# A written order for the tails of two 'down' phases in a two-layer decoder trunk

### What does this kernel compute?

```python
def rms_norm(x, g):
    y = x * lax.rsqrt(jnp.mean(x * x, axis=-1, keepdims=True) + EPS)
    return y * g

def squared_relu_mlp(x, w1, w2):
    return jnp.square(jax.nn.relu(x @ w1)) @ w2

for i in range(DEPTH):                      # DEPTH = 2, x is 1 x 1024 x 1024, float32
    h = rms_norm(x, norm_mix_pre[i])
    m = chunked_gmlp(h, ...) if i % 2 == 0 else stick_breaking_attention(h, ...)
    x = x + rms_norm(m, norm_mix_post[i])
    h = rms_norm(x, norm_ffn_pre[i])
    f = squared_relu_mlp(h, mlp_w1[i], mlp_w2[i])   # w1 1024 x 4096, w2 4096 x 1024
    x = x + rms_norm(f, norm_ffn_post[i])
return x
```

### What was edited?

In both tails the loop over tiles becomes a list written out by hand, on ACT and on DVE. DVE does its additions (`add`) in the same sequence among themselves, but the other items stand elsewhere between them. The four quarters of the split of step 13's left operand (`split`) follow the addition of (11,3) and are parted by the post-norm of tile 2. In the text below, add(j, tp) belongs to step 10 + j. The transposes of tiles 4 to 7 come one place earlier on TensorE, and the waits between ACT's squares follow the new order by counting. The arithmetic of the reference is untouched.

```diff
--- before.py
+++ after.py
@@ -1251,6 +1251,7 @@
             mlp_up(1, 0)
             mlp_down(0, True)
 
+            transposes(2, 4)
             ready(U_V2)
             for t in range(NT):
 
@@ -1258,8 +1259,8 @@
                     pe.wait_ge(down_acc, DOWN_AT[(STEPS - 1, t)] + 1)
                 pe.wait_ge(hT_done, HB + 2 * t + 2)
                 n_item(DVE_EV, FI_V2 + t, t % 4, 0, t, None, t // 4 * UC, wq, hT2).then_inc(front_psum, 1)
-                if t in (0, 1, 3, 4):
-                    transposes(2, {0: 4, 1: 5, 3: 6, 4: 7}[t])
+                if t in (0, 2, 3):
+                    transposes(2, {0: 5, 2: 6, 3: 7}[t])
             ready(U_V2 + 1)
             for t in range(NT):
                 n_item(DVE_EV, FI_V2 + NT + t, t % 4, 1, t, 3, 0, wq, hT2).then_inc(front_psum, 1)
@@ -1394,8 +1395,11 @@
                 if h:
                     ins.then_inc(unit_hi, 1)
 
+            squares = {"m": 0, "x": 0}
+
             def square_m(b, t):
                 n = NT * (b - 1) + t
+                squares["m"] = n + 1
                 if b == 3:
                     act.wait_ge(dve_evac, FI_O - FI_V2 + O_AT[(3, t)] + 1)
                 elif b == 1:
@@ -1403,20 +1407,20 @@
                 else:
                     act.wait_ge(down_acc, DOWN_N * (b // 2 - 1) + finishes(t)[-1] + 1)
                 wait(act, m_sq, n)
-                act.wait_ge(x_sq, NT * b + max(0, t - 1) if b < 4 else NT * 4)
+                act.wait_ge(x_sq, squares["x"])
                 act.activation(junk[:], acc[:, t, :], ACT.Square, accum_out=ss[:, 0, t:t + 1]).then_inc(m_sq, 1)
                 act.wait_ge(m_sq, n + 1)
                 act.activation(rt[:, 0, t:t + 1], ss[:, 0, t:t + 1], ACT.Sqrt, bias=eps[:, 0:1], scale=1.0 / D).then_inc(m_rt, 1)
 
             def square_x(b, t):
                 n = NT * b + t
+                squares["x"] = n + 1
                 if b:
                     x_new(act, b, t)
                 else:
                     act.wait_ge(x_in[t % 4], 16 * (t // 4 + 1))
                 wait(act, x_sq, n)
-                if b:
-                    act.wait_ge(m_sq, NT * (b - 1) + min(t + 2, NT))
+                wait(act, m_sq, squares["m"])
                 act.activation(junk[:], xt[t % 4][:], ACT.Square, accum_out=ss[:, 1, t:t + 1]).then_inc(x_sq, 1)
                 act.wait_ge(x_sq, n + 1)
                 act.activation(rt[:, 1, t:t + 1], ss[:, 1, t:t + 1], ACT.Sqrt, bias=eps[:, 0:1], scale=1.0 / D).then_inc(x_rt, 1)
@@ -1448,23 +1452,42 @@
 
             def boundary(b):
 
-                for t in range(NT):
-                    if t == 2:
-                        down_take_w(b // 2 - 1, STEPS - 1)
-                        down_take_a(b // 2 - 1, STEPS - 1)
-                    square_m(b, t)
-                    if b < 4:
-                        if t >= 3:
-                            take_hi(b, t - 3)
-                        if t:
-                            square_x(b, t - 1)
-                        if t == 3:
-                            act.wait_ge(down_a_lo, STEPS)
-                            hi(U_V2, 0, wq, stage_q)
-                if b < 4:
-                    square_x(b, NT - 1)
-                    for t in range(NT - 3, NT):
-                        take_hi(b, t)
+                layer, onward = b // 2 - 1, b < 4
+                square_m(b, 0)
+                square_m(b, 1)
+                if onward:
+                    square_x(b, 0)
+                down_take_w(layer, STEPS - 1)
+                if onward:
+                    square_x(b, 1)
+                down_take_a(layer, STEPS - 1)
+                square_m(b, 2)
+                square_m(b, 3)
+                if onward:
+                    take_hi(b, 0)
+                    square_x(b, 2)
+                    square_x(b, 3)
+                    act.wait_ge(down_a_lo, STEPS)
+                    hi(U_V2, 0, wq, stage_q)
+                square_m(b, 4)
+                if onward:
+                    take_hi(b, 1)
+                square_m(b, 5)
+                if onward:
+                    take_hi(b, 2)
+                    square_x(b, 4)
+                    square_x(b, 5)
+                square_m(b, 6)
+                if onward:
+                    take_hi(b, 3)
+                square_m(b, 7)
+                if onward:
+                    take_hi(b, 4)
+                    square_x(b, 6)
+                    take_hi(b, 5)
+                    square_x(b, 7)
+                    take_hi(b, 6)
+                    take_hi(b, 7)
                     act.wait_ge(down_psum, DOWN_N)
                     hi(U_V2 + 1, 1, wq, stage_q)
 
@@ -1873,23 +1896,6 @@
                     quad_split(layer, p, 1)
                 for p, i in QUADS[NT + 10:]:
                     quad_split(layer, p, i)
-
-            def boundary(b, finish):
-
-                for t in range(NT):
-                    finish(t)
-                    if b < 4 and t >= 2:
-                        pre_norm(b, t - 2)
-                    post_norm(b, t)
-                    if b < 4 and t >= 3:
-                        take_lo(b, t - 3)
-                if b < 4:
-                    pre_norm(b, NT - 2)
-                    take_lo(b, NT - 3)
-                    pre_norm(b, NT - 1)
-                    take_lo(b, NT - 2)
-                    take_lo(b, NT - 1)
-
 
             for t in range(NT + 1):
                 if t < NT:
@@ -2168,17 +2174,71 @@
                 for k in range(KU):
                     down_split(layer, STEPS - 2, k)
 
-            def finish_down(layer):
-                def finish(t):
-                    for k in finishes(t):
-                        down_add(layer, *DOWN[k])
-                    if t == 2:
-                        for k in range(KU):
-                            down_split(layer, STEPS - 1, k)
-                return finish
+            def boundary(b):
+
+                layer, onward = b // 2 - 1, b < 4
+
+                def add(j, tp):
+                    down_add(layer, STEPS - 4 + j, tp)
+
+                def split(k):
+                    down_split(layer, STEPS - 1, k)
+
+                def pre_n(t):
+                    if onward:
+                        pre_norm(b, t)
+
+                def lo(t):
+                    if onward:
+                        take_lo(b, t)
+
+                add(0, 0)
+                add(0, 1)
+                add(1, 0)
+                post_norm(b, 0)
+                add(1, 1)
+                post_norm(b, 1)
+                add(0, 2)
+                pre_n(0)
+                add(0, 3)
+                add(1, 2)
+                pre_n(1)
+                add(1, 3)
+                split(0)
+                split(1)
+                post_norm(b, 2)
+                split(2)
+                split(3)
+                add(2, 0)
+                post_norm(b, 3)
+                add(2, 1)
+                lo(0)
+                pre_n(2)
+                add(3, 0)
+                add(3, 1)
+                pre_n(3)
+                post_norm(b, 4)
+                lo(1)
+                add(2, 2)
+                post_norm(b, 5)
+                add(2, 3)
+                lo(2)
+                pre_n(4)
+                add(3, 2)
+                pre_n(5)
+                add(3, 3)
+                post_norm(b, 6)
+                lo(3)
+                post_norm(b, 7)
+                pre_n(6)
+                lo(4)
+                lo(5)
+                pre_n(7)
+                lo(6)
+                lo(7)
 
             mlp(1, 0)
-            boundary(2, finish_down(0))
+            boundary(2)
 
 
             for u in range(D // UC):
@@ -2273,7 +2333,7 @@
                     o_part(u, m).then_inc(dve_evac, 1)
             boundary_up(3, 1, o_finish)
             mlp(3, 1)
-            boundary(4, finish_down(1))
+            boundary(4)
 
 
 
```

### What did one profiled run look like?

One profiled execution on the slowest core, in us unless ns is written; L12 is line 12 of the kernel. 1 busy time (PEld: TensorE's weight loads), 2 busy tenths in 40 slices (PEclk: granted clock), 3 DMA queues, 4 the chain that ended last, 5 costly groups with the idle time before them and its releaser, 6 DMA issues.

```text
span 2613.5 us, 35461 instructions
## 1 busy us (share of the span) xinstructions
PE 2520.7 (96%) x13100; PEld 2141.8 (82%) x13100; DVE 1485.9 (57%) x1959; ACT 1031.2 (39%) x1508; POOL 1115.4 (43%) x718
## 2 busy tenths in 40 slices
PE   7999999997999999999999999999998999999997
PEld 7998888886888887887898877877896888888886
DVE  3215655649655578767511136666257655588775
ACT  5223211225444433334301138878344444443332
POOL 2211221226555547555322214545245555556554
PEclk9999999999999999999999999999999999999999
DMA  5223112132444464444323544544232444564443
GB/s 170 83 95 113 65 49 81 64 103 91 169 150 150 152 239 156 145 161 155 120 97 142 178 138 105 120 97 121 81 113 77 164 154 146 205 213 166 137 162 115
DMA packets 180417, 342.56 MB, mean 131 GB/s; under 512 B 12224, under 2 KB 95168, under 8 KB 178240
## 3 DMA queue, kind: packets, MB, share of 16 engines
q1 hardware_dynamic: 173632, 311.47, 36.7%
q10 hardware_dynamic: 6656, 29.36, 2.8%
HBM read 235.95 MB, written 104.86 MB: 130 GB/s over the span
## 4 chain that ended last, share of the span: by engine, by line
PE 78%; DVE 8%; issue 4%; ACT 4%; DMA 3%; POOL 2%; SPq 0%; DVEq 0%; ACTq 0%; POOLq 0%
PE psum L1185 21%; PE psum L1231 17%; PE psum L1000 13%; PE psum L987 13%; PE psum L1011 4%; PE psum L1321 4%; PE psum L1291 2%; PE psum L1308 2%; DVE stick L2231 1%; PE psum L1104 1%; DMA a_raw<-a_forms 1%; DVE ra_lo L2106 1%; ACT brk L1720 1%; POOL rw_lo L929 1%; ACT psum L1726 1%
## 5 line engine op out<-in xcount | busy, mean ns | idle before, releaser
L1231 PE MATMUL psum<-rw_hi,ra_hi 128*128 128x512 f32 x896 | 352.4, 393 | 18.4 <-DVE acc L2124 14.1
L1231 PE MATMUL psum<-rw_hi,ra_lo 128*128 128x512 f32 x896 | 351.0, 392 | 0.0
L1231 PE MATMUL psum<-rw_lo,ra_hi 128*128 128x512 f32 x896 | 350.8, 392 | 0.0
L832 POOL TENSOR_TENSOR w_lo<-stage,w_hi 128x1024 fp32r<-128x1024 f32 x54 | 129.4, 2417 | 482.9 <-ACT w_hi L1387 482.9
L929 POOL TENSOR_TENSOR rw_lo<-blk,rw_hi 128x512 fp32r<-128x512 f32 x152 | 234.9, 1575 | 181.3 <-ACT rw_hi L1542 181.1
L2106 DVE TENSOR_TENSOR ra_lo<-a_raw,ra_hi 128x512 fp32r<-128x512 f32 x224 | 228.0, 1026 | 24.1 <-ACT ra_hi L1531 24.0
L1531 ACT ACTIVATE ra_hi<-a_raw 128x2048 fp32r<-128x2048 f32 x56 | 107.4, 1917 | 338.9 <-PE psum L1231 215.5
L2231 DVE TENSOR_TENSOR_SCAN stick<-psum,brk 128x128 f32<-128x128 f32 (+7 forms) x128 | 172.5, 1354 | 115.4 <-ACT psum L1726 115.0
L948 POOL TENSOR_TENSOR brk<-brk,stick 128x128 f32<-128x128 f32 (+7 forms) x128 | 153.0, 1206 | 188.0 <-DVE stick L2231 176.1
L1000 PE MATMUL psum<-w_hi,hT_hi 128*128 128x256 f32 x768 | 218.8, 285 | 2.5 <-DVE hT_lo L2238 1.4
L1000 PE MATMUL psum<-w_lo,hT_hi 128*128 128x256 f32 x768 | 217.7, 283 | 0.0
(11 more groups left out here) (233 smaller groups left out, 6424.1 us busy)
## 6 DMA issues: line engine op xcount, KB each, us to landing
a_raw<-a_forms SPq DMA_DIRECT2D x56, 1024.0 KB, 6.0
a_forms<-a_out SPq DMA_DIRECT2D x64, 512.0 KB, 3.1
blk<-mlp_w_in SPq DMA_DIRECT2D x28, 1024.0 KB, 5.4
a_forms<-a_out SPq DMA_DIRECT2D x32, 768.0 KB, 3.3
stage<-a_w_in_in SPq DMA_DIRECT2D x16, 1024.0 KB, 5.5
stage<-mlp_w_in SPq DMA_DIRECT2D x16, 1024.0 KB, 6.0
raw<-mlp_w_in SPq DMA_DIRECT2D x32, 512.0 KB, 5.4
x_res<-xt SPq DMA_DIRECT2D x24, 512.0 KB, 4.8
```

What stands on the lines that cost most here:

```text
L832: pool.tensor_tensor(w[b][1][:, c], raw[:, c], w[b][0][:, c].bitcast(F32), ALU.subtract).then_inc(unit_ready, 1)
L1231: mm = pe.matmul(psum[:, down_bank(n, tp), :], ring_a[n % 3][sa][:, k, tp * P:(tp + 1) * P], ring_w[n % 3][sw][:, k, :], start=(p in (1, 2 ...
```

### How long did it take before?

| what | value |
|---|---|
| median of the timed runs | 2613.77 us |
| the profiled execution, its own time | 2615.19 us |
| its span in the profile | 2613.5 us |
| TensorE (PE) busy | 2520.7 us, 96% |
| DVE busy | 1485.9 us, 57% |
| ACT busy | 1031.2 us, 39% |
| POOL busy | 1115.4 us, 43% |
| share of PE in the chain that ended last | 78% |
| granted TensorE clock, 1150 to 1400 us | 0.98 of full |
| granted TensorE clock, 2480 to 2613.5 us | 0.96 of full |

### Faster or slower?

New time over old: 0.9968, so close to no change.

The changed kernel takes 2606.72 us (median of 8 runs, 2603.45 to 2609.77) where the one before takes 2614.30 us (median of 8, 2613.17 to 2616.24). The ratio is 0.9968, with a 95% interval of 0.9959 to 0.9976: faster by 0.32%, or 7.6 us between the medians. The profiled execution spans 2605.0 us, after 2613.5 us. The instruction count of every engine is the same.

A forecast was written before the change was run, and what follows sets the result against it. TensorE was taken to bound both tails, except where it waits for DVE; gains of 8.1 us in layer 0 and 1.1 us in layer 1 sum to 9.2 us, giving 2604.6 us, range 2599.5 to 2610 us.

The forecast's parts named there:

- TensorE waits for DVE's bank-freeing additions, and the change shortens that: Both tails: TensorE waits for DVE additions that must free a bank, 9.0 us in layer 0, 3.8 us in layer 1.
- (13,0) starts 5 us earlier, so that the wait of 6.8 us leaves 1.5 to 2 us, and the one of 2.2 us goes: Layer 0's tail: (13,0) about 5 us earlier, 1.5 to 2 of 6.8 us left; second wait and its slow stretch go.
- The slow stretch behind the first wait: Layer 0's tail: the slow 24 matmuls behind TensorE's first wait stay slow; 5.49 us is the undisturbed time.
- The earlier transposes may wait 1 us: Layer 0's tail, TensorE: tile 5's earlier transposes may wait 1 us for a low part.
- Layer 0 gives 8.1 us: Layer 0's tail, total gain: 5 + 2.2 + 1.9 - 1 = 8.1 us.
- In layer 1, 1.5 of 3.8 us are left: Layer 1's tail: the split's later start eats much; 1.5 of 3.8 us of wait stay, a gain of 2.3 us.
- Tile 6's post-norm behind the last addition costs 1.2 us at the end: End of layer 1: tile 6's post-norm, now behind the last addition, pushes tile 7 back by about 1.2 us.
- The slow matmuls behind layer 1's wait: Layer 1's tail: the slow clock behind TensorE's wait is kept.
- the 1.1 forecast: Layer 1's tail, total gain: 1.1 us, from 2.3 us of wait saved and about 1.2 us lost at the end.

### Why was the prediction nearly right in its sum, and where its steps missed?

(Here (12,0) is step 12's product for the first quarter of the tokens; step 12 is `add(2, ...)` in the diff, and (13,0) runs in the bank that the addition of (12,0) empties.)

The cause of the gain is the place, on DVE, of the additions that empty a PSUM bank TensorE needs next. With the additions of step 12 put back behind the items ahead of which they had been moved, and the rest of the change kept (the new place of the addition of (11,3) too), the kernel takes 2614.15 us, as the one before (ratio 0.9999, 0.9990 to 1.0008). With the additions of step 12 and of (11,3) moved ahead in the kernel before, and nothing else, it takes 2601.06 us (0.9949, 0.9935 to 0.9962), less than the changed kernel's 2606.72 (0.9968, 0.9959 to 0.9976). The two were timed in different rounds and their intervals touch, but the runs hardly meet: 2598.16 to 2603.50 and 2603.45 to 2609.77. What else the change does brings nothing in sum, as the first of these runs shows; which of the other parts gain and which cost was tried for the transposes alone. What one of these additions is worth depends on where the others stand: in the changed kernel, putting back those of (12,0) and (12,1) alone cost 1.8 us between the medians (2608.47 us) and those of (12,2) and (12,3) as well 5.7 us more; in the kernel before, three moved ahead gave 6.8 us and all five 12.5. The prediction was 2604.6 us with a range of 2599.5 to 2610.

*TensorE waits for DVE's bank-freeing additions, and the change shortens that.* This held. Waits of 9.0 us in layer 0 fell to 2.9, and 3.8 us in layer 1 to 2.7.

*(13,0) starts 5 us earlier, so that the wait of 6.8 us leaves 1.5 to 2 us, and the one of 2.2 us goes.* Nearly: 2.36 us were left, and the second is gone. The split of step 13's left operand, four quarters on DVE, took 2.53 and 3.44 us in its two halves, where the forecast had 5.35 for the whole. Missed was a wait of 0.5 us ahead of (11,3): tile 0's pre-norm now stands ahead of the addition of (10,3) and took 2.87 us, as POOL was working, where an undisturbed one takes 1.28. With what that wait cost, (13,0) started 3.6 us earlier, counted from the addition of (11,0), and not 5.

*The slow stretch behind the first wait (24 matmuls that take longer than the 5.5 us of undisturbed ones) stays.* Wrong for the profiled execution: 24 matmuls took 5.55 us, where they had taken 7.92, a gain of 2.4 us that the forecast did not have. It is no property of this order but luck: with only the transposes put back, which come later, the same wait (2.37 us) was followed by 24 matmuls in 7.18 us.

*The earlier transposes may wait 1 us.* Mis-sized, and the largest miss in layer 0. They waited 0.6 and 2.0 us, and the slow stretch behind them (1.94 us for 8 transposes and 6.42 for 48 matmuls, against 0.87 and 5.75) cost 1.7 us more: 4.3 us instead of 1. With the transposes back in their old places that part of the tail took 27.6 us instead of 32.2. The chain of the trace shows why DVE was late there: it stood 2.01 us ahead of tile 4's pre-norm, for a residual addition that POOL began 2.2 us after it could have, behind 6.29 us of work on the next weights. The other part is DVE's own durations: from the addition of (11,0) to tile 3's low part it was busy 41.8 us where it had been 36.9; 2.0 us of that is further work and 2.9 us are longer instructions. The reading that fits the rows is that its norms overlap POOL's instructions more often, now that it stands idle less; beside POOL single ones take up to 2.87 us instead of 1.28. So of the 10.2 us of idle time that the new list takes from DVE, 2.9 us came back as longer instructions. The forecast had no term for POOL.

*Layer 0 gives 8.1 us.* It gave 5.1, and would have given about 2.7 with the slow stretch kept, as the forecast had it.

*In layer 1, 1.5 of 3.8 us are left.* Mis-sized: 2.65 us are left, a gain of 1.2 and not 2.3. Here are the split's halves and the addition of (12,0) in the changed kernel:

```profile
2570.24 1.94 DVE L2112 TENSOR_TENSOR ra_lo<-a_raw,ra_hi 128x512 fp32r<-128x512 f32 x2
...
2573.49 3.45 DVE L2112 TENSOR_TENSOR ra_lo<-a_raw,ra_hi 128x512 fp32r<-128x512 f32 x2
...
2576.86 0.68 DVE L2130 TENSOR_TENSOR acc<-psum,acc 128x512 f32<-128x512 f32 x1
```

The second half is slow, beside POOL's residual addition of tile 2, but both together took 5.39 us, and the whole split had taken 5.34. So the split took what the forecast had for it; where it stands was laid out wrong. The addition of (11,3), about 5.35 us of split, tile 2's norm between them and the addition of (12,0) bring (13,0) 8.05 us behind the start of the first of these additions, and TensorE was free after 5.4: that makes 2.65 us of wait, and not 1.5. With the split whole and ahead of the addition of (11,3), and all the additions ahead, there is no wait in layer 1. No run undid the parting alone.

*Tile 6's post-norm behind the last addition costs 1.2 us at the end.* The wrong sign. I took the last addition's start, 2605.45 us, for the end of TensorE's work. The last matmul had ended at 2603.24 us, and the addition had stood 2.2 us behind tile 6's norm. Now it starts at once and tile 7's norm is delayed by 1.0 us instead: from the last matmul to the end it was 10.3 us and is 9.1. This step gains 1.2 us. The slow matmuls behind layer 1's wait stayed, as forecast (24 in 7.1 us before and in 7.0 after). Layer 1 gave 2.4 us against the 1.1 forecast, and with its new lists alone the kernel took 2611.88 us beside 2614.38.

The sum, 9.2 us forecast and 7.6 measured between the medians, came close because the misses of 3 us too much in layer 0 and 1.3 us too little in layer 1 partly cancel, and because in layer 0 a gain of 2.4 us that the forecast did not have stood against misses of 5.3 us: 3.6 at the transposes and 0.9 ahead of (13,0), and 0.9 in the first wait and in what came behind the second. That closeness is luck in part.

My first theory after the result fell too. In the kernel before, moving only the addition of (12,0) with the one of (11,3) gave 4.5 us of the 10 to 15 I expected (2609.83 us), as the wait went on to the next bank; with (12,1) as well it went on to (13,2), where it was 7.8 us. A wait for an in-order engine that is behind is not removed by freeing one bank; it is found at the next one.

### What carries over to other kernels?

Where one engine waits for banks that an in-order engine empties, list all the emptying instructions of the phase and look at what stands ahead of each: the wait moves to whichever is latest, so here moving two gave 4.5 us, three 6.8 and all five 12.5. Look too at what a third engine does in that time: POOL's work on the next weights held up the residual that the earlier transposes needed. Count an in-order engine's work at its durations while its neighbours work, not at its undisturbed ones, and take the end of a producer from its own last record, never from the start of its consumer. Undo parts of a change that works: here the reordered transposes cost 4.6 us in their own stretch of the trace, and 1.8 us of the whole tail. And check in the trace that an edit puts an instruction where it was meant to stand.

### What did the runs show of the hardware?

The clock behind a wait of the same length differs from run to run. Behind 2.36 us of idle TensorE the granted clock of the next 5.6 us was 1.00; behind 2.37 us, in the same place of a kernel that differs only further on, it was 0.76 over 7.2 us. Here are both stretches (columns as above), the changed kernel and the one with the transposes put back:

```profile
1238.20:1243.80 5.60, 5.53 (x24) 4.57 (x25) 5.41 (x7) 2.02 (x5) 2.40 (x1) 1.00 0.17 67
```

```profile
1241.30:1248.50 7.20, 7.13 (x24) 5.73 (x25) 5.39 (x7) 3.65 (x6) 2.41 (x2) 0.76 0.32 95
```

Behind 2.17 us, the wait ahead of (13,2), the next transposes started 7.2 us later in each of the four traces that had that wait, and behind 1.78 and 1.18 us in the same place 5.6 us later. In the slow stretch behind the wait of 4.2 us, in the kernel with two additions moved, the mean granted clock over 5.3 us was 0.50, which is the lower of the two levels, 1.2 GHz. The Trainium skill, "TensorE: Matmul & The Clock Gate", section "What's actually happening", says that the window in which activity is judged runs freely, so that the number of slow matmuls varies from run to run; the two stretches above are in keeping with that, though they come from two kernels and so do not show it alone. The clock may also be why the changed kernel's times spread over 6.3 us (2603.45 to 2609.77) where the ones before spread over 3.1 beside them (and over up to 5.9 beside other kernels), but no run shows that.
